# In the up projection of a two-layer decoder trunk, the seven products move from positions 6 and 7 of a pair of blocks to 8 and 9, and the steps behind a block are laid out anew

### What does this kernel compute?

```python
def conv_ffn(h, w_up, conv_w, conv_b, w_down):
    u = causal_dwconv(h @ w_up, conv_w, conv_b)
    gate, val = jnp.split(u, 2, axis=-1)
    return (jax.nn.gelu(gate) * val) @ w_down
```

### What was edited?

The two product positions become 8 and 9: the gate half's seven plain chunks, then the first chunk of the value half `(1, 0)`, then the products, then six plain chunks. The copy of product one goes from step 10 to 11, the parts of `up_add` from 11, 12 and 4 to 12, 13 and 3. The stages become a table: scaling and transposes at stage 6 for the gate half and 4 for the value half (before 5 and 5), the taps at 12, 13, 14, their adds at 14 and 15, the gelu at 16, the value half's split at 16 (ACT) and 17 (DVE). Stages 16 and 17 are new, so steps 0 and 1 of a pair call `mlp_post` for the value half of the pair before the last one, and down's first steps do the same for the last fast pair. SP puts at steps 2 and 8 and fetches at 4 and 12 (before 1, 9 and 3, 11). DVE waits for the put before it overwrites the tile with the next transposes. The second part of `up_add` waits for the products alone. The flags that clear or close a bank move to the matmuls that are now first and last in it.

```diff
 UP_FAST = PAIRS - 2
 UP_PAIR = KC - 1
 UP_CHUNKS = ([(0, c) for c in range(KC)] + [(1, c) for c in range(KC)],
-             [(0, c) for c in range(KC - 2)] + [(0, UP_PAIR), (1, UP_PAIR), (0, KC - 2)] + [(1, c) for c in range(KC - 1)])
+             [(0, c) for c in range(UP_PAIR)] + [(1, 0), (0, UP_PAIR), (1, UP_PAIR)] + [(1, c) for c in range(1, UP_PAIR)])
 UP_FAST_AT = UP_CHUNKS[1].index((0, UP_PAIR))
-UP_LAST = KC
-UP_FOLD_AT = (11, 12, 4)
-UP_COPY_AT = 10
+UP_COPY_AT, UP_FOLD_AT = 11, (12, 13, 3)
+TURN_AT, TAPS_AT, ADDS_AT, GELU_AT = (6, 4), (12, 13, 14), (14, 15), 16
+SPLIT_AT = (16, 17)
+PUT_AT, FETCH_AT = (2, KC), (4, KC + 4)
 UP_ONE, UP_FIVE, UP_SIX, UP_SEVEN = 2, 3, 6, 7
...
+        def move_up(ph, j, i):
+
+            if i in PUT_AT:
+                put(ph.n_up + 2 * j + PUT_AT.index(i))
+            if i in FETCH_AT:
+                fetch_up(ph, j, FETCH_AT.index(i))
+
         def up_loads(ph, j, fast):
 
             for i, (half, p) in enumerate(UP_CHUNKS[fast]):
                 load(w_up[ph.layer], ph.q_up + 4 * j, i, bass.ds(j * NB + half * D_FF, NB), p)
-                if i % KC == 1:
-                    put(ph.n_up + 2 * (j - 1) + i // KC)
-                if i % KC == 3:
-                    fetch_up(ph, j - 1, i // KC)
+                move_up(ph, j - 1, i)
...
@@ -747,7 +749,10 @@
                 if i < KC:
                     mlp_post(KC + c, ph, 0, j - 1, fast_last)
                     mlp_post(c, ph, 1, j - 1, fast_last)
+                    if not (isinstance(j, int) and j == 1):
+                        mlp_post(2 * KC + c, ph, 1, j - 2, None)
                 else:
+                    mlp_post(2 * KC + c, ph, 0, j - 1, None)
                     mlp_post(KC + c, ph, 1, j - 1, fast_last)
                     mlp_post(c, ph, 0, j, fast)
 
@@ -755,7 +760,7 @@
 
             k = ph.layer * 2 * PAIRS + 2 * j + half
             pad = pad_v if half else pad_g
-            if stage == 5:
+            if stage == TURN_AT[half]:
 
                 if fast:
                     eng.wait_ge(up_added, 2 * (UP_FAST * ph.layer + j - 1) + half + 1)
@@ -766,26 +771,26 @@
                     row = ps[:, 4 * half + t, :]
                     ins = act_f(row, row, ACT.Copy, scale=rstd[:, S + t:S + t + 1])
                 ins.then_inc(rows_scaled, 1)
...
+            if stage == TAPS_AT[0]:
                 eng.wait_ge(moved, 16 * (ph.m_up + 2 * j + half + 1))
                 for t in range(BT):
                     w = conv_at(ph.layer, FFN_TAPS - 1, half, j, t)
                     b = conv_b_at(ph.layer, half, j, t)
                     act_f(by_quad(pad[:, t, 0:S]), h_tiles[:, :, t, :], ACT.Identity, scale=w, bias=b)
-            if stage == 12:
+            if stage == TAPS_AT[1]:
                 for t in range(BT):
                     ins = act_f(by_quad(tap_t[:, t, :]), h_tiles[:, :, t, :], ACT.Copy,
                                 scale=conv_at(ph.layer, 1, half, j, t))
                 ins.then_inc(tap_first, 1)
-            if stage == 13:
+            if stage == TAPS_AT[2]:
                 for t in range(BT):
                     ins = act_f(h_tiles[:, :, t, :], h_tiles[:, :, t, :], ACT.Copy,
                                 scale=conv_at(ph.layer, 0, half, j, t))
                 ins.then_inc(tap_last, 1)
-            if stage == 15 and half == 0:
+            if stage == GELU_AT and half == 0:
                 eng.wait_ge(conv_done, k + 1)
                 act_f(pad_g[:, :, 0:S], pad_g[:, :, 0:S], ACT.Gelu_apprx_tanh).then_inc(gelu_done, 1)
-            if stage == 15 and half == 1:
+            if stage == SPLIT_AT[0] and half == 1:
                 g = ph.layer * PAIRS + j
                 eng.wait_ge(prod_ready, g + 1)
                 act_f(act[:, bass.ds(j * BT, BT), 0, :], pad_v[:, :, 0:S], ACT.Copy).then_inc(act_hi, 1)
@@ -1148,31 +1155,31 @@
 
             pe.wait_ge(lo_ready, RING * q + c + 1)
             product(UP_ONE, x(0, 0), w(c, 0), True, True)
-            product(0, x(0, 1), w(c, 1), False, False).then_inc(chunk_used, 1)
+            product(0, x(0, 1), w(c, 1), False, True).then_inc(chunk_used, 1)
             pe.wait_ge(lo_ready, RING * q + c + 2)
-            product(4, x_sum(2), w(c + 1, 1), True, False).then_inc(chunk_used, 1)
+            product(4, x_sum(2), w(c + 1, 1), False, False).then_inc(chunk_used, 1)
             pe.wait_ge(up_split, 2 * f + 1)
             product(UP_SEVEN, x_sum(1), diff(1), True, True)
             product(UP_FIVE, x_sum(3), diff(0), True, True)
             pe.wait_ge(up_split, 2 * f + 2)
             product(UP_SIX, x_sum(0), diff(2), True, True)
-            product(1, x(1, 1), diff(3), False, False).then_inc(up_used, 1)
+            product(1, x(1, 1), diff(3), False, True).then_inc(up_used, 1)
 
         def up_pair(ph, j, fast):
 
             q = ph.q_up + 4 * j
             pe.wait_ge(acc_drained, ph.n_up + 2 * j - 1)
             for i, (half, p) in enumerate(UP_CHUNKS[fast]):
-                if i == (UP_FAST_AT if fast else KC):
+                if i == UP_CHUNKS[fast].index((1, 0)):
                     pe.wait_ge(acc_drained, ph.n_up + 2 * j)
                 if fast and i == UP_FAST_AT:
                     up_products(UP_FAST * ph.layer + j - 1, q, i, p)
                 if not fast:
                     chunk_values(q, i, 4 * half, i % KC == 0, i % KC == KC - 1)
                 elif p != UP_PAIR:
-                    chunk_values(q, i, 4 * half, i in (0, UP_LAST + 1), i in (UP_LAST, 2 * KC - 1), p, half == 1)
-
-        def chunk_values(q, c, bank, first, last, p=None, begun=False):
+                    chunk_values(q, i, 4 * half, p == 0, i == 2 * KC - 1, p)
+
+        def chunk_values(q, c, bank, first, last, p=None):
 
 
 
@@ -1183,7 +1190,7 @@
                     k = CT * (c % KC if p is None else p) + u
                     x_hi, x_lo = (xs[:, k, a, t * P:(t + 1) * P] for a in range(2))
                     out = ps[:, bank + t, :]
-                    mm(out, x_hi, w_hi[:, s, u, :], start=first and u == 0 and not (begun and t == 0), stop=False)
+                    mm(out, x_hi, w_hi[:, s, u, :], start=first and u == 0, stop=False)
                     mm(out, x_hi, w_lo[:, s, u, :], start=False, stop=False)
                     ins = mm(out, x_lo, w_hi[:, s, u, :], start=False, stop=last and u == CT - 1)
             ins.then_inc(chunk_used, 1)
@@ -1790,7 +1797,7 @@
                 step.sync()
                 step(tt(up_part[:, 2, :], up_part[:, 1, :], ps[:, UP_SEVEN, :], ALU.add))
             if part == 1:
-                eng.wait_ge(chunk_used, chunk_end(q, UP_LAST))
+                eng.wait_ge(up_used, f + 1)
                 step.sync()
                 tt(ps[:, 0:2, :], ps[:, 0:2, :], up_part[:, 0:3:2, :], ALU.add).then_inc(up_added, 1)
                 eng.wait_ge(up_added, 2 * f + 1)
@@ -1818,38 +1825,42 @@
                 if i < KC:
                     mlp_post(KC + c, ph, 0, j - 1)
                     mlp_post(c, ph, 1, j - 1)
+                    if not (isinstance(j, int) and j == 1):
+                        mlp_post(2 * KC + c, ph, 1, j - 2)
                 else:
+                    mlp_post(2 * KC + c, ph, 0, j - 1)
                     mlp_post(KC + c, ph, 1, j - 1)
                     mlp_post(c, ph, 0, j)
 
         def mlp_post(stage, ph, half, j):
             n, k = ph.n_up + 2 * j + half, ph.layer * 2 * PAIRS + 2 * j + half
             pad = pad_v if half else pad_g
-            if stage == 5:
+            if stage == TURN_AT[half]:
 
                 eng.wait_ge(rows_scaled, ph.scaled_up + 2 * j + half + 1)
+                eng.wait_ge(put_out, 16 * QUADS * (ph.m_up + 2 * j + half))
                 step(v.transpose(flip_by_seq[:, 0], flip_from[:, 4 * half]))
                 v.transpose(flip_by_seq[:, 1], flip_from[:, 4 * half + 1]).then_inc(acc_drained, 1)
                 eng.wait_ge(acc_drained, n + 1)
-            if stage == 13:
+            if stage == ADDS_AT[0]:
 
                 eng.wait_ge(tap_first, k + 1)
                 to = pad[:, :, 1:S + 1]
                 step(tt(to, to, tap_t[:, :, :], ALU.add))
-            if stage == 14:
+            if stage == ADDS_AT[1]:
 
                 eng.wait_ge(tap_last, k + 1)
                 step.sync()
                 to = pad[:, :, 2:S + 2].rearrange("p t (i n) -> p t i n", i=QUADS)
                 tt(to, to, h_quads.rearrange("p i (t n) -> p t i n", t=BT), ALU.add).then_inc(conv_done, 1)
                 eng.wait_ge(conv_done, k + 1)
-            if half and stage >= 14:
+            if half and stage >= ADDS_AT[1]:
                 g = ph.layer * PAIRS + j
-                if stage == 14:
+                if stage == ADDS_AT[1]:
                     eng.wait_ge(gelu_done, g + 1)
                     tt(pad_v[:, :, 0:S], pad_v[:, :, 0:S], pad_g[:, :, 0:S], ALU.mult).then_inc(prod_ready, 1)
                     eng.wait_ge(prod_ready, g + 1)
-                if stage == 15:
+                if stage == SPLIT_AT[1]:
```

(9 more changed lines are left out.)

1 line of the change is left out of this document (removed).

### What does the profiler show before the change?

One profiled execution on the slowest core, in us unless ns is written; L12 is line 12 of the kernel. 1 busy time (PEld: TensorE's weight loads), 2 busy tenths in 40 slices (PEclk: granted clock), 3 DMA queues, 4 the chain that ended last, 5 costly groups with the idle time before them and its releaser, 6 DMA issues.

```text
span 2176.1 us, 28498 instructions
## 1 busy us (share of the span) xinstructions
PE 2167.0 (100%) x9780; PEld 1795.9 (83%) x9780; DVE 1706.7 (78%) x1968; ACT 1360.0 (63%) x1950; POOL 16.6 (1%) x48
## 2 busy tenths in 40 slices
PE   9999999999999999999999999999999999999999
PEld 8888888887888888888888888888888888888887
DVE  7877866788888887887776676577888888878875
ACT  6654445677777777655555555556777777766553
POOL 2000000000000000000000000000000000000000
PEclk9999999999999999999999999999999999999999
DMA  8666667777777787666676777567877787777774
GB/s 276 218 210 211 200 191 242 218 236 239 246 248 239 245 253 237 208 223 213 228 245 201 233 263 242 186 220 217 257 229 253 229 255 232 257 237 217 238 246 156
DMA packets 269357, 500.15 MB, mean 230 GB/s; under 512 B 18928, under 2 KB 56832, under 8 KB 269136
## 3 DMA queue, kind: packets, MB, share of 16 engines
q1 hardware_dynamic: 267408, 492.78, 71.3%
q0 software_dynamic: 1424, 5.60, 0.7%
q10 hardware_dynamic: 432, 0.56, 0.1%
HBM read 457.15 MB, written 41.71 MB: 229 GB/s over the span
## 4 chain that ended last, share of the span: by engine, by line
PE 82%; DVE 7%; DMA 4%; ACT 3%; issue 3%; SPq 0%; ACTq 0%; DVEq 0%
PE ps L1186 16%; PE ps L1188 16%; PE ps L1187 16%; PE ps L1081 7%; PE ps L1083 7%; PE ps L1082 7%; PE ps L1058 4%; DMA h<-turn_line 2%; PE ps L1092 2%; PE ps L1094 2%; PE ps L1093 2%; DVE w_lo L1419 2%; PE ps L1062 2%; ACT w_hi L620 1%; DMA raw<-w_down 1%
## 5 line engine op out<-in xcount | busy, mean ns | idle before, releaser
L1419 DVE TENSOR_TENSOR w_lo<-raw,w_hi 128x1024 fp32r<-128x1024 f32 x744 | 897.9, 1222 | 347.2 <-ACT w_hi L620 334.6
L620 ACT ACTIVATE w_hi<-raw 128x1024 fp32r<-128x1024 f32 x744 | 770.9, 1053 | 441.4 <-PE ps L1188 165.2
L1186 PE MATMUL ps<-w_hi,xs 128*128 128x512 f32 x1904 | 743.2, 390 | 0.3 <-DVE w_lo L1419 0.3
L1187 PE MATMUL ps<-w_lo,xs 128*128 128x512 f32 x1904 | 740.8, 389 | 0.0
L1188 PE MATMUL ps<-w_hi,xs 128*128 128x512 f32 x1904 | 740.8, 389 | 0.0
L1186 PEld LDWEIGHTS ps<-w_hi,xs 128*128 128x128 f32 x1904 | 357.4, 188 | 75.7 <-DVE w_lo L1419 2.1
L1188 PEld LDWEIGHTS ps<-w_hi,xs 128*128 128x128 f32 x1904 | 357.4, 188 | 74.6
L1187 PEld LDWEIGHTS ps<-w_lo,xs 128*128 128x128 f32 x1904 | 357.5, 188 | 73.5
L1081 PE MATMUL ps<-w_hi,act 128*128 128x512 f32 x736 | 286.9, 390 | 0.4 <-DVE w_lo L1419 0.2
L1082 PE MATMUL ps<-w_lo,act 128*128 128x512 f32 x736 | 286.4, 389 | 0.0
L1083 PE MATMUL ps<-w_hi,act 128*128 128x512 f32 x736 | 286.4, 389 | 0.0
(11 more groups left out here) (312 smaller groups left out, 2004.8 us busy)
## 6 DMA issues: line engine op xcount, KB each, us to landing
raw<-w_up SPq DMA_DIRECT2D x352, 512.0 KB, 4.4
raw<-w_in SPq DMA_DIRECT2D x191, 512.0 KB, 4.5
raw<-w_down SPq DMA_DIRECT2D x176, 512.0 KB, 4.8
turn_line<-cross SPq DMA_DIRECT2D x284, 128.0 KB, 2.4
h<-turn_line SPq DMA_DIRECT2D x71, 512.0 KB, 5.3
raw<-w_out SPq DMA_DIRECT2D x64, 512.0 KB, 4.8
prob_line<-probs_t SPq DMA_DIRECT2D x12, 192.0 KB, 3.7
probs<-prob_line SPq DMA_DIRECT2D x3, 768.0 KB, 6.3
```

The lines of the kernel that those rows point to most:

```text
L620: act_f(w_hi[:, s, :, :], raw[:, s, :, :], ACT.Copy).then_inc(hi_ready, 1)
L1186: mm(out, x_hi, w_hi[:, s, u, :], start=first and u == 0 and not (begun and t == 0), stop=False)
L1187: mm(out, x_hi, w_lo[:, s, u, :], start=False, stop=False)
L1419: tt(w_lo[:, s, :, :], raw[:, s, :, :], w_hi[:, s, :, :].bitcast(F32), ALU.subtract).then_inc(lo_ready, 1)
```

### How fast was the old version?

| | |
|---|---|
| timed executions, median | 2179.55 us (2175.43 to 2180.16, 3 of them) |
| profiled execution | 2177.84 us, span 2176.1 us |
| PE busy with matmuls | 2167.0 us, 9780 matmuls |
| DVE busy | 1706.7 us |
| ACT busy | 1360.0 us |
| up, plain chunks (L1186 to L1188) | part of 5712 matmuls, 389 to 390 ns each by their records |
| DMA | 500.15 MB, 230 GB/s |

### Faster or slower?

Change in run time: +0.68%.

The changed kernel takes 2194.02 us (median of 6 runs, 2193.56 to 2196.92), the kernel before on the same chip 2179.86 us (6 runs, 2175.43 to 2181.87): a ratio of 1.0068 [1.0055, 1.0081], 14.2 us slower. The profiled execution took 2196.92 us, span 2195.1 us, and was the slowest of its six.

A forecast was written before the change was run, and what follows sets the result against it. PE (TensorE) was taken to bound the kernel, busy 2167.0 of 2176.1 us. Stops at pair starts of 26.0 us, less 5.65 won, plus 1.5 for late fetches, gave +22 on 2177.84: 2200 us, range 2188 to 2217.

The forecast's parts named there:

- The 5.65 us that can be won: PE's loss in up over both layers, from products waiting for DVE's up_lo; all the change could win.
- The lead falls by 2.4 instead of 4.3: Ahead of the products: how early w_lo is finished before PE needs it drops 2.4 us, ending the waits there.
- One chunk of cover: Behind the products, PE has two chunks instead of three while ACT's copy holds up the next split: 2.72 us less.
- Z: Start of the first plain chunk behind the products; the first split behind the copy was forecast at Z + 3.01.
- The dense part of 14.23 us and the branch: DVE's sums to position 0's split, plus 0.54 us at the loop's branch: PE loses 1.57 us per pair start.
- the lower bound: Stop at position 0 without DVE's 0.70 us idle for ACT in the dense part: 0.87 us, giving 2188 us.
- First and last starts at 1.0 each: Pair starts without the loop's branch back, two per layer, lose 1.0 us each instead of 1.57.
- 1.5 us for late fetches: Allowance in the sum because position 8 has a lead of only 0.4 us, with nothing to spare.
- Rival 2: A late fetch delays the gate's tap; position 8 stops too, 0.9 us a pair: 2216 us, chance 0.12.
- The added wait of step 4: Value half's transposes wait for ACT's scaling behind the gate's first tap and its fetch; position 5 keeps 2.2 us lead.
- Rival 1, half of it: The dense part shrinks as ACT comes earlier, leaving a stop of 0.7 to 0.9 us: 2185 to 2190, chance 0.08.
- Rival 4: The stops lower PE's clock: half clock for the chunk behind each of 18 stops, 2249 us, chance 0.01.

The follow-up runs named there:

- steps_alone: The changed kernel with products back at 6 and 7, copy at 10 and sums at 11, 12 and 3: 2172.14 us, 0.9978 of the kernel before.
- no_copy: The changed kernel without ACT's copy of product one; DVE's first sum reads a tile of x instead: 2171.88 us, 0.9980 of the kernel before.
- copy_at_10: The changed kernel with ACT's copy behind the split of position 10 instead of 11: 2211.13 us, 1.0158 of the kernel before.
- turn_at_5: The changed kernel with the value half's scaling and transposes back at step 5, SP's put left behind load 8: 2237.26 us, 1.0278 of the kernel before.
- turn_at_5_put_9: The changed kernel with the value half's transposes back at step 5 and their put behind load 9: 2194.29 us, 1.0069 of the kernel before.

### Why was the prediction right, and by how much it was off?

The forecast was 2200 us (+22 on the profiled execution); the profiled executions differ by 19.1, the medians by 14.2, and 2194.02 lies in the range. By its steps:

- **The 5.65 us that can be won** were recovered. The loss for `up_lo` is gone after the change, and `steps_alone` shows it by itself (loss 0.1, 4.4 us faster).
- **The lead falls by 2.4 instead of 4.3 ahead of the products.** In `steps_alone` the products have 2.5 and 2.1 us where they had 1.05. In the changed kernel the fall from position 7 to 8 is 2.7 us in most pairs, 0.3 more than the sum: position 8 has 0.3 (predicted 0.4), position 9 has 1.0.
- **One chunk of cover is lost at the copy.** Z + 3.00 came as predicted (3.01), the lead at 12 is 2.4 (predicted 2.43), ACT's idle time ahead of the copy 3.65 (over 3). `no_copy` and `copy_at_10` show that this is the cause.
- **The dense part of 14.23 us and the branch: this is the term that was mis-sized.** The split of position 0 came at Z + 17.33, not Z + 17.78. First, DVE's idle time of 0.70 us ahead of the second split is 0.37 now: ACT's tap for `pad_v` (628.49) no longer waited for its fetch, as it had by 0.21, and starts 0.95 us behind ACT's split instead of 1.26. That makes 0.33, about the half of what the lower bound allowed; the prediction knew this term, and put it at nothing in its middle by leaving the pair shown as it was. Second, I took the 14.23 whole and added 0.54 for the branch; but in the trace of before there were already 0.12 us between the product's end and that split, which the branch replaces. That makes the other 0.12. The other way go 0.06 us from the split's end to PE's start, which I left out, and a loss behind the stop of 0.13, not 0.11. A start in the loop costs 1.17 to 1.30 us instead of 1.57 (1.19 on average in layer 0, 1.27 in layer 1), and the nine of a layer 10.1 and 10.7 instead of 13.0. The two layers together: 20.9, not 26.0, and the products in the loop are mostly 44.0 to 44.2 us apart, not 44.4.
- **First and last starts at 1.0 each:** measured 0.8 for the first, 0.9 and 1.0 for the last.
- **1.5 us for late fetches:** what the 18 pairs lost beyond position 0 is 21.99 - 20.9 = 1.1 us. Most of it is one stop at position 8, 0.78 us and 0.11 behind it, in the pair of layer 1 whose products start at 1581.09. It was not the fetch. SP's four puts took 3.39 us to issue there (1.98 in the pair at 654.42), the next load was issued behind them, and the differences waited for weights:

```profile
1568.64 3.39 SPq L449 DMA_DIRECT2D turn_line<-cross  x4
...
1576.98 1.23 DVE L1774 TENSOR_TENSOR up_w<-raw 128x1024 f32<-128x1024 f32 x1 [1.34 <-DMA raw<-w_up]
```

  So the zero that the prediction gave to loads held back by puts did not hold in this pair. Why these puts took longer stays open. Rival 2, a stop at position 8 in every pair by a late fetch, did not come; the stops of `turn_at_5` stand at the same place but have this other cause, loads behind a put.
- **The added wait of step 4 costs nothing at PE.** ACT and DVE do wait there, as described:

```profile
649.76 2.08 ACT L779 ACTIVATE pad_g<-h,par 128x256 f32<-128x256 f32 x4 [0.32 <-DMA h<-turn_line]
...
653.08 0.72 DVE L1842 STREAM_TRANSPOSE cross<-ps 128x512 f32<-128x512 f32 x1 [1.37 <-ACT ps L772]
```

  but position 5 keeps a lead of 2.1 (predicted 2.2), and `turn_at_5_put_9`, without this arrangement, has the same time.
- **Rival 1, half of it** (stops of 0.7 to 0.9) is where the stops of the first and last starts fell, not the rest. **Rival 4**: around the stops of the changed kernel the granted clock stayed at 1.00, the upper level:

```profile
640.00:650.00 10.00, 9.10 (x41) 7.24 (x39) 8.88 (x9) 5.21 (x6) 0.00 (x0) 1.00 0.79 240
```

- **From the profile to the medians.** 26.0 less 5.65 plus 1.5 should have been 20.9 less 5.66 plus 1.1, or +16.3, which is what the starts give (21.99 - 5.66). The other 2.8 us by which the two profiled executions differ lie outside the fast pairs. The last 2 us between this and the 14.2 of the medians are within the 6 us over which the runs of before spread.

The prediction weighed the length of a matmul by the Trainium skill's page VectorE: DVE Perf Modes, in its section on the TRN2 errata: by its 216 ns PE would have stood for an estimated 2.2 us at each start. Measured is 1.05 to 1.16 in the loop, and the products of `steps_alone`, with no stop between them, are 42.84 us apart, 226.7 ns for each of 189. The measurement decides.

### What carries over to other kernels?

Where one engine's queue waits for the end of a block (here ACT's copy), count how many tiles the bottleneck still has in hand at that moment and how much dense work follows before the queue is level again; moving the block later by two positions and the wait by one takes a tile away, even if every instruction stays the same. Spreading the work ahead of a wait and moving the wait are two edits: measured apart, the first won 0.2 to 0.3%, and the second, made on top of the first, lost over three times as much (without the first it lost 3.5%). And a step that is moved takes its DMA issue with it: with the put left one load too early, the same step cost 42 us, with it moved along nothing that the time shows.
